# Mamba mixer of a two-layer decoder step on one core: convolution per tile in place, first gate projected at the phase's end, sample work inside the second gate's steps, weights' high parts rounded by ScalarE

## The chip, the cores and the metric

The kernel runs on one core of a Trainium2 chip, as one program. The metric is the time of one execution on the device in microseconds, median of three runs. All matrix products run on TensorE (PE in the profile), the rest on VectorE (DVE), ScalarE (ACT) and GpSimd (POOL); SyncE (SP) only starts the weight transfers.

## What is computed

One step of a two-layer trunk for 1024 prompt tokens and 8 sample tokens (T = 1032 columns, all in float32). Layer 0 is a Mamba-2 mixer and a squared-ReLU MLP, layer 1 differential attention and an MLP. The change concerns the mixer:

```python
zxbcdt = x @ w_in                      # (l, 1024) @ (1024, 6176)
z, xbc, dt_raw = split(zxbcdt)
xbc = silu(causal_conv(xbc, prefix, conv_w, conv_b))   # width 4, per channel
xh, bmat, cmat = split(xbc)            # 32 heads of 64; 8 groups of 128 states
y, h_final = ssd_scan(xh, softplus(dt_raw + dt_bias), -exp(a_log), bmat, cmat, h0)   # chunks of 128
y = (y + d_skip * xh) * silu(z)
y = grouped_rms_norm(y) * norm_g
return y @ w_out, conv_state, h_final
```

The convolution and the scan run over the prompt in order; each of the 8 sample tokens has its own convolution state and its own 64x128 state per head.

## The kernel before, in words

Activations lie transposed: partitions are features, columns are the 1032 tokens. Every product with weights is made of three TensorE passes (high part of the weights by high part of x, high by low, low by high). A weight *unit* is eight 128x128 blocks, 512 KB. SyncE loads units one after the other into two slots of `wraw`; GpSimd splits each one (`split`, L324 to 330): first the high part `wh` (L326, a copy that rounds), then the low part `wl` (L329, a subtraction). It may split unit u when TensorE has begun unit u-1 (`unit_begun`), and TensorE may start unit u when `w_split` says so. A *job* is one output tile of 128x1032, made in three *chunks* of 344 columns, each in one PSUM bank of `jb`; a chunk with all of x is 24 matmuls (L353), a chunk of the output projection is 6. A bank is given back (`bank_free`) by whoever has read it.

The mixer works group by group (8 groups of 4 heads, `project_group` and then `scan_group`; group 0 is written out, groups 1 to 7 are a hardware loop on every engine).

- `project_group` (the *first phase*): four jobs: two tiles of x, one of B, one of C. ScalarE copies each chunk to `pre` (L896) and, scaled and biased, to `ct` (L897), VectorE adds the three other taps there (L1321, and L1323 for the samples), ScalarE takes tanh into `xbc` (L885), VectorE forms the SiLU (L1329). Meanwhile the previous group's result is gated and normed: `gate`, `norm_sums`, `norm_root`, `invert` (whose result TensorE spreads at L415), `norm`, `norm_hi`, `norm_lo`. At the very end VectorE copies `tg`, clears the state `hst` and signals `h_zero` (L1402 to 1406).
- `scan_group`: eight steps, one per 128 tokens. In a step TensorE first does the small products that need no state (L443 to 453), then those with the state (L460, which waits for `h_zero` or for `h_done` of the step before), then *fill*: projection chunks that need nothing of the scan. ScalarE forms exponentials and copies, VectorE the masked decays (L1412 to 1415) and signals `m_ready`. Then TensorE does L481 and L485 and signals `ssd_b`, and VectorE adds up (L1423, L1424) and signals `h_done`.
- The fill is the tables `FILL_FIRST` (group 0) and `FILL`: the two gates z (6 chunks of 24 matmuls) and, from group 1 on, the eight output jobs o of the previous group (24 chunks of 6). Before, a gate chunk z stands in steps 3 to 7 and the o jobs in steps 0 to 2; in group 0, z stands in steps 0, 1, 2, 4, 5, 6. ScalarE takes a z chunk (L956, L853), VectorE the o chunks (L1285), and VectorE forms the gate (L1429).
- The 8 sample states come by DMA to `pre`. After step 2 VectorE decays them (L1434, L1437). In steps 3 to 6 TensorE broadcasts B or C of four samples at the step's end (L499), and VectorE then does `sample_step` (L1389 to 1395) behind `h_done`.

After the mixer the last group is normed and projected with nothing beside it, then come layer norm, MLP, attention and the second MLP, which the change doesn't touch.

Of the kernel before, what the change touches and what calls it, by code (L numbers as in the profile page):

```python
# [23 lines left out]
F32 = mybir.dt.float32  # L24
# [47 lines left out]
FILL_FIRST = {0: (("z", 0, 0),), 1: (("z", 0, 1),), 2: (("z", 0, 2),), 4: (("z", 1, 0),), 5: (("z", 1, 1),), 6: (("z", 1, 2),)}  # L72
# [11 lines left out]
GROUP_ORDER = (0, 1, 2, 3, 4, 5, 6, 7)  # L84
# [36 lines left out]
def program(nc, a, o):  # L121
    with ExitStack() as ctx:
# [3 lines left out]
        def sem(name):  # L126
# [23 lines left out]
        xbc = sb("xbc", [P, 4, T], F32, m)  # L150
        zs = sb("zs", [P, 2, T], F32, m)
        y = sb("y", [P, 2, T], F32, m)
        pre = sb("pre", [P, 2, 4 + T], F32, m)
# [100 lines left out]
        w_split = sem("w_split")  # L254
        unit_begun = sem("unit_begun")
# [4 lines left out]
            conv_done tanh_done xbc_done z_full z_done bc_full bc_used a_hi a_lo h_zero d_full ssd_in ssd_off ssd_b  # L260
# [59 lines left out]
        def _(pool):  # L320
            def split(slot, loaded, begun):
# [7 lines left out]
                nc.gpsimd.tensor_tensor(wl[slot][:], wraw[:, slot], wh[slot][:].bitcast(F32),  # L329
                                        ALU.subtract).then_inc(w_split, 1)  # L330
# [5 lines left out]
            with pool.Fori(1, (UNITS - 1) // 2) as i:  # L336
# [6 lines left out]
        def _(pe):  # L343
# [75 lines left out]
            def project_group(at, n, fin):  # L419
# [4 lines left out]
                jobs(at, 1, KD, xh, xl)  # L424
                if fin:
                    rms_sums(n - 1, "rms_full", "sq_sum", zs[:, 0], 0)
                jobs(at, 1, KD, xh, xl)
                if fin:
                    rms_spread(n - 1, "rms_scale", "rms_inv")
                jobs(at, 1, KD, xh, xl)  # L430

            def scan_group(at, n, out):
# [3 lines left out]
                for c in range(CHUNKS):  # L436
                    cols = slice(c * CHUNK, (c + 1) * CHUNK)

                    pe.wait_ge(s["xbc_done"], 12 * n + 10 + chunk_with(c))
# [23 lines left out]

                    for what, j, *zc in (FILL if out else FILL_FIRST).get(c, ()):
                        if what == "z":
                            if zc[0] == 0:
                                zp = (unit(at), *at.job())
                            chunk_of(zp, zc[0], 0, KD, xh, xl)
                        else:
                            if j == 0:  # L470
                                pe.wait_ge(s["y_lo"], 2 * n)
                            if j % 4 == 0:
                                slot = unit(at)
                            op = (slot, *at.job())
                            for oc in range(NCH):
                                chunk_of(op, oc, j % 4, 2, yh, yl)
# [10 lines left out]
                    if c == S_STEP:  # L487
# [3 lines left out]
                    if S_STEP < c <= S_STEP + 4:  # L491
                        k = c - S_STEP - 1
                        if k:
                            pe.wait_ge(s["bc_used"], 4 * n + k)
                        else:
                            pe.wait_ge(s["dec_ready"], n + 1)
                        for b in range(4):
                            col = SEQ + 4 * (k // 2) + b
                            last = mm(aux[:, 4, b * 128:(b + 1) * 128], xbc[:, 2 + k % 2, col:col + 1].to_broadcast([P, P]),  # L499
                                      ident[:], start=True, stop=True)  # L500
                        last.then_inc(s["bc_full"], 1)
# [309 lines left out]
        def _(act):  # L811
# [42 lines left out]

            def norm_sums(p):
# [17 lines left out]
            def project_group(at, n, fin):  # L873
# [7 lines left out]
                def tanh(x):  # L881

                    t, cols = x // NCH, slice(x % NCH * CW, x % NCH * CW + CW)
                    act.wait_ge(s["conv_done"], 12 * n + x + 1)
                    af(xbc[:, t, cols], ct[:, cols], ACT.Tanh).then_inc(s["tanh_done"], 1)  # L885

                for t in range(4):
                    _, done = at.job()
                    for c in range(NCH):
                        x = NCH * t + c  # L890
# [8 lines left out]
                        if x:  # L899
                            tanh(x - 1)  # L900
                        if x == 0 and fin:
                            norm_sums(n - 1)
                        if x == 0 and not fin:

                            act.wait_ge(s["cs_stored"], 32)
                            load_sums(n)
# [5 lines left out]
                        if x == 7 and fin:  # L912
                            norm_root(n - 1)
                        if x == 10 and fin:
                            norm_hi(n - 1)
                tanh(11)
                act.wait_ge(s["cnew_full"], 4 * n + 4)
                act.dma_start(o["conv_new"][:, bass.ds(n, 1)].rearrange("p a t k -> p (a t) k"), cnew[:]).then_inc(s["cnew_out"], 16)

            def scan_group(at, n, out):  # L920
                act.wait_ge(s["xbc_done"], 12 * n + 12)
                for t in range(2):
# [991 lines left out]
```

## Time and profile before

| what | value |
|---|---|
| median of three runs | 3462.4 us (3460.59 to 3464.64) |
| the profiled execution: time, span | 3463.84 us, 3462.0 us |
| TensorE busy | 3258.8 us, 94% |
| VectorE, ScalarE, GpSimd busy | 2051.5, 952.0, 1016.8 us |
| mean granted clock of TensorE | 0.961 |
| one group of the mixer (groups 1 to 7) | 136.6 us |

The page gives busy time by engine; the window view gives the same for stretches that one chooses; the view of waits says which operation of which engine an idle stretch ended with; the timeline has single operations (start, length, engine, line). The lengths of matmuls overlap, since they are pipelined. Times are microseconds from the start of the span.

### The profile page before, as it was taken

What the parts mean: (1) busy time and instruction counts of PE and PEld (TensorE: products, weight loads), DVE (VectorE), ACT (ScalarE), POOL (GpSimd) and SP (SyncE); (2) the same over time, 40 slices, a digit from 0 to 9 for tenths busy, and PEclk for the clock granted to TensorE, in tenths of its full rate; (3) what the DMA queues carried; (4) which work ended last, traced back from release to release, by engine and by line L of the source; (5) the groups of instructions that cost most, each with busy time, mean ns of one, the idle gap of its engine ahead of it and who ended that gap; (6) DMA issues with size and microseconds to landing.
All of it is one profiled execution on the core that took longest, in us unless ns stands there. A gap on an engine that the chain in (4) does not pass through costs nothing.

```text
span 3462.0 us, 54848 instructions
## 1 busy us (share of the span) xinstructions
PE 3258.8 (94%) x20874; PEld 3115.6 (90%) x20874; DVE 2051.5 (59%) x3129; ACT 952.0 (27%) x2420; POOL 1016.8 (29%) x455
## 2 busy tenths in 40 slices
PE   7899999999998799999999899999986999999997
PEld 7888999989888799999999888888875999999996
DVE  7677677677675863333434856677666733343336
ACT  4334334333343221111110233433433311111112
POOL 3222223232231144333433222222210334333341
PEclk9999999999999799999999899999997999999997
DMA  3111111111110012431111132222210111111111
GB/s 112 52 44 46 52 49 46 44 58 46 43 64 33 19 49 81 140 110 50 44 49 49 36 104 90 85 80 78 73 61 7 43 49 44 49 49 44 49 43 56
DMA packets 86340, 200.86 MB, mean 58 GB/s; under 512 B 9417, under 2 KB 47177, under 8 KB 85617
## 3 DMA queue, kind: packets, MB, share of 16 engines
q1 hardware_dynamic: 35552, 139.54, 11.7%
q10 hardware_dynamic: 50592, 58.37, 5.5%
q8 instruction: 165, 2.70, 0.3%
q14 instruction: 31, 0.25, 0.0%
HBM read 166.86 MB, written 39.60 MB: 60 GB/s over the span
## 4 chain that ended last, share of the span: by engine, by line
issue 61%; PE 21%; POOLq 10%; POOL 6%; SPq 1%; DMA 1%; DVE 0%; ACT 0%; ACTq 0%; DVEq 0%
PE jb L353 20%; POOLq L328 10%; POOL wl L329 6%; SPq L301 1%; DMA wraw<-in_wstream 1%; PE aux L527 0%; ACT acc L1002 0%; DVE acc L1469 0%; POOLq L336 0%; POOLq L325 0%; SPq L278 0%; SPq L284 0%; DVE lnq L1473 0%; ACT lnq L990 0%; PE aux L534 0%
## 5 line engine op out<-in xcount | busy, mean ns | idle before, releaser
L326 POOL TENSOR_TENSOR wh<-wraw,one 128x1024 fp32r<-128x1024 f32 x225 | 457.3, 2032 | 2348.1 <-PE jb L353 1649.7
L353 PE MATMUL jb<-xh,wh 128*128 128x344 f32 x2616 | 846.2, 323 | 26.7 <-issue 16.5
L353 PE MATMUL jb<-xl,wh 128*128 128x344 f32 x2616 | 838.3, 320 | 0.0
L353 PE MATMUL jb<-xh,wl 128*128 128x344 f32 x2616 | 837.9, 320 | 0.0
L329 POOL TENSOR_TENSOR wl<-wraw,wh 128x1024 fp32r<-128x1024 f32 x225 | 559.2, 2485 | 32.0
L1285 DVE TENSOR_TENSOR acc<-jb,acc 128x344 f32<-128x344 f32 x504 | 255.6, 515 | 463.2 <-PE jb L353 458.7
L353 PEld LDWEIGHTS jb<-xh,wh 128*128 128x128 f32 x2616 | 494.0, 189 | 33.3 <-issue 24.4
L353 PEld LDWEIGHTS jb<-xh,wl 128*128 128x128 f32 x2616 | 493.9, 189 | 0.0
L353 PEld LDWEIGHTS jb<-xl,wh 128*128 128x128 f32 x2616 | 493.6, 189 | 0.1
L353 PE MATMUL jb<-hh,wh 128*128 128x344 f32 x1536 | 492.2, 320 | 0.0
L353 PE MATMUL jb<-hl,wh 128*128 128x344 f32 x1536 | 490.9, 320 | 0.0
L353 PE MATMUL jb<-hh,wl 128*128 128x344 f32 x1536 | 490.4, 319 | 0.0
L1036 ACT ACTIVATE rl<-jb 128x344 f32<-128x344 f32 x192 | 87.9, 458 | 1066.0 <-PE jb L353 1039.0
L1526 DVE TENSOR_TENSOR rl<-rl 128x344 f32<-128x344 f32 x192 | 157.8, 822 | 365.4 <-ACT hh L1038 365.2
L353 PEld LDWEIGHTS jb<-hh,wh 128*128 128x128 f32 x1536 | 288.8, 188 | 3.4 <-DVE acc L1285 3.4
L353 PEld LDWEIGHTS jb<-hh,wl 128*128 128x128 f32 x1536 | 288.5, 188 | 0.0
L353 PEld LDWEIGHTS jb<-hl,wh 128*128 128x128 f32 x1536 | 288.1, 188 | 0.0
L1528 DVE TENSOR_TENSOR hl<-rl,hh 128x344 fp32r<-128x344 f32 x192 | 228.8, 1192 | 14.7 <-issue 0.5
L1321 DVE SCALAR_TENSOR_TENSOR ct<-pre,pg,ct 128x344 f32<-128x344 f32 (+1 forms) x288 | 204.4, 712 | 42.5 <-ACT ct L897 24.1
L647 PE MATMUL jb<-xh,wh 128*128 128x344 f32 x504 | 166.8, 331 | 0.0
L647 PE MATMUL jb<-xh,wl 128*128 128x344 f32 x504 | 161.4, 320 | 0.0
L647 PE MATMUL jb<-xl,wh 128*128 128x344 f32 x504 | 160.9, 319 | 0.0
(267 smaller groups left out, 5108.9 us busy)
## 6 DMA issues: line engine op xcount, KB each, us to landing
wraw<-in_wstream SPq DMA_DIRECT2D x225, 512.0 KB, 3.2
pre<-in_state ACTq DMA_DIRECT2D x16, 512.0 KB, 4.2
out_ssm_s<-pre ACTq DMA_DIRECT2D x16, 512.0 KB, 3.2
kgat<-in_cache_k SPq DMA_DIRECT2D x16, 512.0 KB, 5.4
vgat<-in_cache_v SPq DMA_DIRECT2D x16, 512.0 KB, 6.4
past<-kgat ACTq DMA_DIRECT2D x8, 1024.0 KB, 5.6
past<-vgat ACTq DMA_DIRECT2D x8, 1024.0 KB, 5.8
acc<-in_xT SPq DMA_DIRECT2D x8, 516.0 KB, 7.3
```

The costliest lines, as they stand in the source:

```text
L301: pages = [sp.value_load(a["ptab"][0:1, k:k + 1], min_val=0, max_val=PHYS - 1) for k in range(NB * PAGES)]
L326: nc.gpsimd.tensor_tensor(wh[slot][:].rearrange("p k m -> p (k m)"), wraw[:, slot].rearrange("p k m -> p (k m)"), one[:].to_broadcast([P, ...
L328: pool.drain()
L329: nc.gpsimd.tensor_tensor(wl[slot][:], wraw[:, slot], wh[slot][:].bitcast(F32), ALU.subtract).then_inc(w_split, 1)
L353: last = mm(jb[:, c, 0:CW], w[slot][:, j * kt + k], x[:, k, cols], start=(k == 0 and p == 0), stop=(k == kt - 1 and p == 2))
L647: last = mm(jb[:, 2, 0:CW], w[slot][:, k], x[:, k, c * CW:(c + 1) * CW], start=(k == 0 and p == 0), stop=(k == KD - 1 and p == 2))
L1036: af(rl[:, x % 4], jb[:, x % 3, 0:CW], ACT.Relu).then_inc(bank_free[x % 3], 1)
L1285: tt(acc[:, k, cols], jb[:, c, 0:CW], acc[:, k, cols], ALU.add).then_inc(bank_free[c], 1)
L1321: last = stt(ct[:, t0:t1], src[:, 1 + k + t0:1 + k + t1], w(k), ct[:, t0:t1], ALU.mult, ALU.add)
L1526: tt(rl[:, x % 4], rl[:, x % 4], rl[:, x % 4], ALU.mult)
L1528: tt(hl[b][:, j, cols], rl[:, x % 4], f(hh[b][:, j, cols]), ALU.subtract).then_inc(s["h_ready"], 1)
```

## The change

The numbers of rows are as before in the diff's "-" lines. In short:

1. The convolution is added up in `xbc` itself, and tanh goes to `ct`; for the first three tiles it is done for the whole tile (one operation of 1024 columns per tap), for the fourth still in chunks. The samples' taps are multiplied once for all tiles (`sample_taps`). ScalarE no longer waits for each chunk's SiLU before it takes the next chunk; it waits for `y_done` (the previous group's skip term, which reads `xbc`) and, from tile 2 on, for the convolution two tiles back.
2. The first gate z is the fifth job of the first phase. The output jobs' chunks stand in steps 0, 1, 5, 6, 7 (6, 6, 4, 4, 4 chunks), the second gate in steps 2, 3, 4. In group 0 there are no output jobs.
3. `begin_scan` (the clearing of `hst`) stands ahead of the third tile's convolution.
4. The samples: decays are spread in step 0; behind step 1 VectorE forms the first gate and decays the states; the broadcasts of B and C stand in steps 2 to 5 ahead of the fill, and VectorE's sample steps 0, 1, 2 stand between `m_ready` and its sum of the same step, the last one in halves behind steps 5 and 6.
5. The small sums and the spread of the norm (L407, L415) move one chunk into the next tile.
6. For the units of the mixer (2 to 63) ScalarE rounds the high part (`split_next`, in its own queue), GpSimd only makes the low part. SyncE loads the units in the new order.
7. Where `xbc` lies in SBUF.

```diff
-FILL = {0: (("o", 0), ("o", 1)), 1: (("o", 2), ("o", 3), ("o", 4), ("o", 5)), 2: (("o", 6), ("o", 7)),
-        3: (("z", 0, 0),), 4: (("z", 0, 1),), 5: (("z", 0, 2),), 6: (("z", 1, 0), ("z", 1, 1)), 7: (("z", 1, 2),)}
-S_STEP = 2
+O_FILL = {0: range(0, 6), 1: range(6, 12), 5: range(12, 16), 6: range(16, 20), 7: range(20, 24)}
+Z_STEP = 2
+BC_STEP = 2
...
-GROUP_ORDER = (0, 1, 2, 3, 4, 5, 6, 7)
+GROUP_ORDER = (0, 1, 2, 3, 6, 4, 7, 5)
+U_POOL = U_MLP0 - 1
...
-            with pool.Fori(1, (UNITS - 1) // 2) as i:
+            with pool.Fori(1, U_POOL // 2) as i:
+                for k in range(2):
+                    pool.wait_ge(w_hi, 2 * i + (k - 1))
+                    low(k)
+            with pool.Fori(U_POOL // 2, (UNITS - 1) // 2) as i:
...
+            def split_next(at):
+
+                u = at.u + 1
+                at.u = u
+                act.wait_ge(unit_begun, at.i * at.du + u)
+                act.wait_ge(raw_in[u % 2], at.i * (8 * at.du) + 16 * (u // 2 + 1))
+                af(wh[u % 2][:].rearrange("p k m -> p (k m)"), wraw[:, u % 2].rearrange("p k m -> p (k m)"),
+                   ACT.Copy).then_inc(w_hi, 1)
...
-                        if t:
-
-                            act.wait_ge(s["xbc_done"], 12 * n + x - 2)
+                        if c == 0:
+                            split_next(at)
+                        if (t, c) == (0, 0) and fin:
+                            act.wait_ge(s["y_done"], n)
+                        if t >= 2 and c == 0:
+                            act.wait_ge(s["conv_done"], 6 * n + t - 1)
                         act.wait_ge(chunk_full, done + c + 1)
                         af(pre[:, t % 2, 4 + c * CW:4 + (c + 1) * CW], jb[:, c, 0:CW], ACT.Copy)
-                        af(ct[:, cols], jb[:, c, 0:CW], ACT.Identity, scale=pg[:, 4 * t + 3:4 * t + 4],
+                        af(xbc[:, t, cols], jb[:, c, 0:CW], ACT.Identity, scale=pg[:, 4 * t + 3:4 * t + 4],
...
+                sample_taps(n)
+                conv(n, 0, at.job()[0])
+                if fin:
+                    invert(n - 1, "rms_sqrt", "rms_inv")
+                silu(n, 0)
+                conv(n, 1, at.job()[0])
+                if fin:
+                    norm(n - 1)
+                silu(n, 1)
+                if fin:
+                    norm_lo(n - 1)
+                begin_scan(n, fin)
+                conv(n, 2, at.job()[0])
+                silu(n, 2)
+                credits, _ = at.job()
+                for c in range(NCH):
+                    conv(n, 3, credits, c)
+                    if c:
+                        silu(n, 3, c - 1)
+                silu(n, 3, NCH - 1)
...
+                    if c == BC_STEP - 1:
+                        gates(n, 0)
+                        scale_states(n)
+                    if c in (BC_STEP + 3, BC_STEP + 4):
+                        sample_step(n, 3, (c - BC_STEP - 3,))
+                gates(n, 1)
```

The order on VectorE, in the loop over groups 1 to 7, between step 2's sum and step 3's (names: `y` the scan's output, `hst` the state, `dm` the decays, `pre` here the sample states, `st` a scratch tile), before:

```order
L1424 TENSOR_TENSOR hst<-aux,hst 128x256
L1432 REGISTER_ALU
L1433 ISA [waits dec_ready]
L1434 TENSOR_TENSOR xdt<-xbc,dts 128x16 [waits s_in]
L1437 TENSOR_TENSOR pre<-pre,dec 128x1024 x2
L1410 REGISTER_ALU
L1412 TENSOR_TENSOR y<-aux,e 128x2x128 [waits e2_ready,ssd_off]
L1413 TENSOR_TENSOR hst<-hst,tg 128x256
L1415 TENSOR_TENSOR dm<-dm,aux 128x512 [waits e_ready]
L1423 TENSOR_TENSOR y<-aux,y 128x2x128 [waits ssd_b]
L1424 TENSOR_TENSOR hst<-aux,hst 128x256
```

And now the same engine between step 1's sum and step 2's:

```order
L1492 SCALAR_TENSOR_TENSOR zs<-ct,zs 128x1032 [waits z_full]
L1462 REGISTER_ALU
L1463 ISA [waits dec_ready]
L1464 TENSOR_TENSOR xdt<-xbc,dts 128x16 [waits s_in]
L1467 TENSOR_TENSOR pre<-pre,dec 128x1024 x2
...
L1505 TENSOR_TENSOR dm<-dm,aux 128x512 [waits e_ready]
L1473 REGISTER_ALU
L1477 TENSOR_TENSOR st<-aux,xdt 128x512 [waits bc_full]
L1479 TENSOR_TENSOR pre<-pre,st 128x512
L1477 TENSOR_TENSOR st<-aux,xdt 128x512
L1479 TENSOR_TENSOR pre<-pre,st 128x512
L1516 TENSOR_TENSOR y<-aux,y 128x2x128 [waits ssd_b]
```

The gate, the decay of the states and the first sample step now all stand between one sum and the next.

On ScalarE, at the end of step 2 (`bt` is the last copy of a step, `dm` the first exponential of the next), now:

```order
L999 ACTIVATE bt<-aux 128x128 [waits m_ready]
L875 REGISTER_ALU
L876 REGISTER_ALU [waits unit_begun]
L877 ACTIVATE wh<-wraw 128x1024 [waits raw_in0]
L964 ISA [waits z_done]
L965 ACTIVATE ct<-jb 128x344 [waits chunk_full]
L869 ACTIVATE zs<-jb 128x344 [waits chunk_full]
L987 ACTIVATE dm<-aux 128x512 [waits d_full]
```

The rounding of the next unit stands right behind `bt`, which waits for the same `m_ready` that releases VectorE's sample step.

On VectorE at the end of the first phase, before (the last SiLUs, then the state):

```order
L1329 SCALAR_TENSOR_TENSOR xbc<-xbc,ct 128x344 [waits tanh_done]
L1402 ISA
L1402 COPY tg<-tok 128x128
L1405 MEMSET hst 128x256 [waits h_out]
L1410 ISA
L1412 TENSOR_TENSOR y<-aux,e 128x2x128 [waits e2_ready,ssd_off]
```

And now the state's clearing, which stands ahead of the third tile's taps:

```order
L1418 TENSOR_TENSOR yl<-y,yh 128x1032 [waits y_hi] x2
L1421 ISA
L1421 COPY tg<-tok 128x128
L1424 MEMSET hst 128x256 [waits h_out]
L1370 REGISTER_ALU
L1377 SCALAR_TENSOR_TENSOR xbc<-pre,pg,xbc 128x1024 [waits bank_free2]
L1377 SCALAR_TENSOR_TENSOR xbc<-pre,pg,xbc 128x1024 x2
```

`h_zero` is signalled ahead of two convolutions instead of behind all of them.

## Rows read from the trace of the kernel before

**Rows 1.** The page, busy time of each engine (share of the span) x instructions.
```profile
PE 3258.8 (94%) x20874; PEld 3115.6 (90%) x20874; DVE 2051.5 (59%) x3129; ACT 952.0 (27%) x2420; POOL 1016.8 (29%) x455
```

**Rows 2.** Busy time by stage: one group; us, then each engine's busy us, PEclk.
```profile
415.20:551.80 136.60, 128.75 (x863) 123.14 (x863) 98.86 (x159) 52.45 (x150) 38.80 (x16) 0.98 0.14 49
```

**Rows 3.** What TensorE waited for in 552:689 (total us, times, longest).
```profile
PE aux L460 <- DVEq L1406: 4.0, 1, 4.0
PE jb L353 <- issue: 1.7, 1, 1.7
PE aux L415 <- DVEq L1342: 1.3, 1, 1.3
PE jb L353 <- ACT ct L897: 0.5, 1, 0.5
```

**Rows 4.** TensorE, step 0: L460 of group 0; of group 4 fill matmuls 1 and 19.
```profile
88.93 0.71 PE L460 MATMUL aux<-xbc,hst 128*128 128x128 f32 x4 [2.64 <-DVEq L1406]
...
620.40 0.63 PE L353 MATMUL jb<-yh,wh 128*128 128x344 f32 x1
...
625.64 0.31 PE L353 MATMUL jb<-yh,wh 128*128 128x344 f32 x1
```

**Rows 5.** Short windows around two waits; the granted clock is PEclk.
```profile
90.00:92.00 2.00, 2.00 (x9) 2.00 (x8) 1.67 (x3) 1.86 (x9) 1.86 (x2) 0.50 0.94 338
562.00:564.00 2.00, 2.00 (x13) 2.00 (x14) 1.87 (x2) 0.00 (x0) 1.52 (x1) 1.00 0.95 367
621.00:623.00 2.00, 2.00 (x9) 2.00 (x8) 1.86 (x2) 1.68 (x9) 1.88 (x1) 0.50 0.96 346
```

**Rows 6.** VectorE at the end of group 4's first phase.
```profile
617.88 1.16 DVE L1329 SCALAR_TENSOR_TENSOR xbc<-xbc,ct 128x344 f32<-128x344 f32 x2
```

**Rows 7.** TensorE and VectorE at the end of step 2 and in step 3 of group 0.
```profile
109.04 0.66 PE L481 MATMUL aux<-dm,xs 128*64 128x128 f32 x8
...
110.31 0.39 PE L443 MATMUL aux<-mbx 128*128 128x512 bf16 x1
...
111.24 1.23 DVE L1429 SCALAR_TENSOR_TENSOR zs<-ct,zs 128x1032 f32<-128x1032 f32 x1
...
111.96 0.61 PE L460 MATMUL aux<-xbc,hst 128*128 128x128 f32 x4
...
115.93 0.68 DVE L1415 TENSOR_TENSOR dm<-dm,aux 128x512 f32<-128x512 f32 x1
...
116.70 0.70 PE L481 MATMUL aux<-dm,xs 128*64 128x128 f32 x6 [4.13 <-DVEq L1416]
```

**Rows 8.** VectorE in group 0: a sample step, and the next operation.
```profile
120.50 0.69 DVE L1389 TENSOR_TENSOR st<-aux,xdt 128x512 f32<-128x512 f32 x1 [0.95 <-PE aux L499]
...
123.74 0.42 DVE L1412 TENSOR_TENSOR y<-aux,e 128x256 f32<-128x256 f32 x1 [0.23 <-issue]
```

**Rows 9.** VectorE and GpSimd at the same time, group 4, steps 1 and 6.
```profile
637.87 1.90 POOL L326 TENSOR_TENSOR wh<-wraw,one 128x1024 fp32r<-128x1024 f32 x1 [12.34 <-PE jb L353]
638.61 0.52 DVE L1285 TENSOR_TENSOR acc<-jb,acc 128x344 f32<-128x344 f32 x1 [0.42 <-PE jb L353]
...
680.24 2.42 POOL L326 TENSOR_TENSOR wh<-wraw,one 128x1024 fp32r<-128x1024 f32 x1 [18.92 <-PE jb L353]
681.76 1.46 DVE L1391 TENSOR_TENSOR pre<-pre,st 128x512 f32<-128x512 f32 x1
```

**Rows 10.** Starts of groups 4 and 0, end of group 7, one rounding by ScalarE.
```profile
562.63 6.18 DVE L1443 SCALAR_TENSOR_TENSOR y<-xbc,pg,y 128x1032 f32<-128x1032 f32 x2
...
564.52 3.21 POOL L329 TENSOR_TENSOR wl<-wraw,wh 128x1024 fp32r<-128x1024 f32 x1
...
1108.81 2.50 DVE L1443 SCALAR_TENSOR_TENSOR y<-xbc,pg,y 128x1032 f32<-128x1032 f32 x2
...
14.55 1.06 ACT L820 ACTIVATE xh<-acc 128x1032 fp32r<-128x1032 f32 x1 [0.22 <-DMA acc<-in_xT]
...
47.79 0.62 PE L353 MATMUL jb<-xh,wh 128*128 128x344 f32 x1 [4.03 <-ACT ct L897]
```

More of the change, by code:

```diff
@@ L254, in program @@
         w_split = sem("w_split")
+        w_hi = sem("w_hi")
         unit_begun = sem("unit_begun")
@@ L462, in scan_group @@
                     last.then_inc(s["ssd_off"], 1)
[L464 to L468, printed above, removed]
-                        else:
[L470 to L473, printed above, removed]
+                    k = c - BC_STEP
+                    if 0 <= k < 4:
+                        if k:
+                            pe.wait_ge(s["bc_used"], 4 * n + k)
+                        else:
+                            pe.wait_ge(s["dec_ready"], n + 1)
+                        for b in range(4):
+                            col = SEQ + 4 * (k // 2) + b
+                            last = mm(aux[:, 4, b * 128:(b + 1) * 128], xbc[:, 2 + k % 2, col:col + 1].to_broadcast([P, P]),
+                                      ident[:], start=True, stop=True)
+                        last.then_inc(s["bc_full"], 1)
+                    z = c - Z_STEP
+                    if 0 <= z < NCH:
+                        if z == 0:
+                            zp = (unit(at), *at.job())
+                        chunk_of(zp, z, 0, KD, xh, xl)
+                    for q in O_FILL.get(c, ()) if out else ():
+                        j, oc = divmod(q, NCH)
+                        if q == 0:
+                            pe.wait_ge(s["y_lo"], 2 * n)
+                        if q % (4 * NCH) == 0:
+                            slot = unit(at)
+                        if oc == 0:
                             op = (slot, *at.job())
-                            for oc in range(NCH):
-                                chunk_of(op, oc, j % 4, 2, yh, yl)
+                        chunk_of(op, oc, j % 4, 2, yh, yl)
                     pe.wait_ge(s["m_ready"], 8 * n + c + 1)
@@ L490, in scan_group @@
                         last.then_inc(s["bcs_full"], 1)
[L491 to L501, printed above, removed]
             at = Place(J_MIX, U_MIX)
@@ L1353, in norm_lo, with begin_scan @@
                     tt(yl[:, t], y[:, t], f(yh[:, t]), ALU.subtract).then_inc(s["y_lo"], 1)
+            def begin_scan(n, fin):
+                nc.vector.tensor_copy(tg[:], tok[:, :, :, bass.ds(n * R, R)])
+                if fin:
+                    dve.wait_ge(s["h_out"], 16 * n)
+                nc.vector.memset(hst[:], 0.0)
+                drain().then_inc(s["h_zero"], 1)
             def project_group(at, n, fin):
@@ L1380, in _, with scale_states, sample_step @@
             b4 = lambda ap: ap.unsqueeze(2).to_broadcast([P, 4, P])
-            def sample_step(n, k):
+            def scale_states(n):
+                dve.wait_ge(s["dec_ready"], n + 1)
+                dve.wait_ge(s["s_in"], 32 * n + 32)
+                tt(xdt[:], xbc[:, 0:2, SEQ:T], dts[:], ALU.mult)
+                for t in range(2):
+                    sv = pre[:, t, 4:4 + SEQ].rearrange("p (b n) -> p b n", b=NB)
+                    tt(sv, sv, dec[:, t].unsqueeze(2).to_broadcast([P, NB, P]), ALU.mult)
+                drain()
+            def sample_step(n, k, tiles=(0, 1)):
                 b0 = 4 * (k // 2)
                 dve.wait_ge(s["bc_full"], 4 * n + k + 1)
-                for t in range(2):
+                for t in tiles:
                     sv = v4(pre[:, t, 4 + b0 * P:4 + (b0 + 4) * P])
@@ L1396, in sample_step, with gates @@
                     drain()
-                if k == 2:
-                    drain().then_inc(s["s_new"], 1)
-                drain().then_inc(s["bc_used"], 1)
-            def scan_group(at, n, out):
-                nc.vector.tensor_copy(tg[:], tok[:, :, :, bass.ds(n * R, R)])
-                if out:
-                    dve.wait_ge(s["h_out"], 16 * n)
-                nc.vector.memset(hst[:], 0.0)
-                drain().then_inc(s["h_zero"], 1)
+                if 1 in tiles:
+                    if k == 2:
+                        drain().then_inc(s["s_new"], 1)
+                    drain().then_inc(s["bc_used"], 1)
+            def gates(n, t):
+                dve.wait_ge(s["z_full"], 2 * n + t + 1)
+                stt(zs[:, t], ct[:], 1.0, zs[:, t], ALU.add, ALU.mult)
+                drain().then_inc(s["z_done"], 1)
+            def scan_group(at, n, out):
+                at.job()
                 for c in range(CHUNKS):
@@ L1416, in scan_group @@
                     drain().then_inc(s["m_ready"], 1)
-                    for what, j, *zc in (FILL if out else FILL_FIRST).get(c, ()):
-                        if what == "o":
-                            add_job(at, j)
-                        elif zc[0] == 0:
-                            at.job()
+                    if c == Z_STEP:
+                        at.job()
+                    if 0 <= c - BC_STEP < 3:
+                        sample_step(n, c - BC_STEP)
+                    for q in O_FILL.get(c, ()) if out else ():
+                        if q % NCH == 0:
+                            _, done = at.job()
+                        add_chunk(done, q // NCH, q % NCH)
                     dve.wait_ge(s["ssd_b"], x + 1)
```

194 lines of the change are left out of this document (102 added, 92 removed).

## Prediction

> **What bounds the kernel now.** I read the page's first part first: TensorE is busy 3258.8 of 3462.0 us, VectorE and ScalarE far less [rows 1]. So only an idle or slow stretch of TensorE can be won. The window view then gives the mixer's groups: one takes 136.60 us, of which TensorE is busy 128.75, and VectorE 98.86, ScalarE 52.45, GpSimd 38.80 [rows 2]. Seven groups alike, so what is won in one is won seven times. The view of waits for one group tells what the idle 7.8 us are [rows 3]: 4.0 us where L460, the first product with the state, waits for `h_zero` (L1406); 1.7 us of issue at the loop's turn, which nothing in the change touches; 1.3 us where the norm's spread waits for the reciprocal; 0.5 us where a bank of `jb` comes back late from ScalarE.
>
> The longest wait costs more than its length. Behind it the granted clock is at the lower level, 0.50 of 2.4 GHz: 9 projection matmuls in 2 us against 13 at full clock [rows 5]. The timeline has 18 of them between 620.40 and 625.64, 5.24 us [rows 4]; at 13 in 2 us they take 2.8. So this wait costs 4.0 + 2.4 = 6.4 us a group. Behind the 1.7 us at the loop's turn the clock stays at 1.00 (562:564), behind the 4.0 us it doesn't [rows 5].
>
> The cause of the 4.0 us: the last SiLUs end at 617.88 + 1.16 = 619.04 [rows 6], and only then is the state cleared, while TensorE has had nothing to do for most of 4.0 us.
>
> **The change part by part.**
>
> *First gate at the phase's end.* One job is 72 matmuls, 11.1 us at 13 in 2 us. TensorE now has it behind the last convolved tile, so the chain of ScalarE's copy, three taps, tanh and SiLU, which outlasted the last projection by more than the 4.0 us, lies wholly under it. `h_zero` is given before the third tile's convolution. The 4.0 us go, and with them the 2.4 us of slow clock: 6.4 us.
>
> *Convolution per tile, sums and spread one chunk later.* ScalarE's taking of a chunk no longer waits for SiLUs, and the reciprocal now stands behind the first tile's convolution instead of after eight chunks; from the second tile's squares to the spread TensorE has almost a tile (11 us). A tap of 1024 columns costs about the 1.23 us of L1429 (1032 columns, two SBUF inputs) [rows 7]; three make 3.7 us a tile. The 1.3 and the 0.5 us go: 1.8 us. If VectorE fell behind by a whole tile they would come back; I keep that for the range.
>
> *High parts on ScalarE.* A rounding costs 1.06 us there (L820, 1032 columns) [rows 10]; ScalarE is idle 84 of 136.6 us [rows 2], eight roundings a group are 8.5 us. It takes about 2 us away from GpSimd per unit, and with them VectorE's delays: VectorE's L1443 took 6.18 us for two while GpSimd worked, and 2.50 with GpSimd idle [rows 10]. At the group's start the unit of the second tile now waits for ScalarE, which waits for `pg_ready`, behind the gate and two L1443. In sum: the gate can start 0.9 us after `ssd_b` (110.31 to 111.24 [rows 7]), takes 1.23, two L1443 take 2.50, and I put 1.3 for the small copies and the loop's turn: 5.9 us. Then 1.06 and 2.4 to 3.2 for the low part (3.21 in [rows 10]): the unit is there 9.4 to 10.2 us behind `ssd_b`. TensorE needs it after 1.7 + 11.1 = 12.8 us. Cover 2.6 us, cost nothing; if ScalarE were more than that late, each us costs seven.
>
> *Sample work in steps 1 to 6.* This is where I expect a new wait. Step 3 of group 0 before has the very sequence that now stands behind step 1: sum, gate, decay of the states, then y, `hst`, `dm` [rows 7]. From the step's first matmul (110.31) to L481 (116.70) are 6.4 us. Step 2 now offers TensorE about 2.0 us of small products, 1.0 of broadcasts and a z chunk of 24 matmuls (3.7): 6.7 us. (Small products: 110.31 to L460's start at 111.96 and a third of a us.) So L481 is just covered. But then VectorE has a sample step to do before its sum. A sample step takes from 120.50 to the next operation at 123.74, 3.2 us [rows 8]. `dm` ends at 116.61, 6.3 us behind the step's start [rows 7]; 0.2 of issue and 3.2 make 9.7; the sum's two operations, 0.9 with their signal, make 10.6. Step 2 lasts 6.7 + 1.3 (L481 at 109.04 to the next step at 110.31) = 8.0 us on TensorE, and step 3 asks for `h_done` 1.65 us after its start (110.31 to 111.96 in the same step), at 9.65. That is a wait of about 0.95 us.
>
> It grows by GpSimd. ScalarE's rounding of the next unit stands right behind `bt` of step 2, which is released by the same `m_ready`: it ends at about 7.7 us, and GpSimd's low part runs from 7.8 to 10.2. An operation of VectorE with two SBUF inputs that meets one of GpSimd waits for its end: L1391 (`pre` plus `st`) started at 681.76 and took 1.46 instead of 0.69 us, to 683.22, while GpSimd's ran to 682.66; L1285, with PSUM as one input, kept 0.52 us under a GpSimd operation [rows 9]. The second L1391 of the sample step is due at 8.8 us and is held until 10.2: it ends near 10.75 instead of 9.5. The wait at L460 of step 3 becomes 2.2 us. I take 2.2, with bounds of 0.95 (not held) and 2.2 + 1.9 (below).
>
> The Trainium skill, "GPSIMD Engine Reference", section Key points, says that GpSimd shares its SBUF interfaces with VectorE and contends with VectorE's instructions that have two SBUF inputs. By this rule the trace agrees: L1391 is held and L1285 is not; by it the sum has 2.2 us and not 0.95 at this place.
>
> Steps 3 and 4 have no gate and no decay: `m_ready` comes near 4 us, the sample step ends near 7, `ssd_b` at 8. The halves behind steps 5 and 6 delay the next y by 0.5 us, hidden by fill. Steps 0 and 1 keep 6 chunks of 6 matmuls.
>
> *Group 0.* The second tile started at 47.79, released by ScalarE's L897 [rows 10]; ScalarE now rounds first (1.06) and GpSimd subtracts (2.4), 2.5 us later than before. It gains the wait at the phase's end, 2.6 us [rows 4], and some 1.8 of slow clock (0.50 in 90:92 [rows 5]). Five of its steps are now without fill instead of two. One without fill and without VectorE's extra work lasts about 5.1 us (`dm` done about 3.8 us after the start when VectorE is free, then 1.3), against 7.0 with fill; the projections themselves are the same number. Five times 1.9 us of idling are 9.5, against about 4.1 in each of two steps before (the one before L481 in [rows 7]); 2.5 - 4.4 + 9.5 - 8.2 + 2.2 is 1.6, and I put 1 us longer, and up to 6 if the clock falls in these steps.
>
> **The sum.** A group: 4.0 + 2.4 + 1.3 + 0.5 - 2.2 = 6.0 us less. Seven groups: 42. Group 0: 1 more. The last group's norm, MLP and attention: nothing. 42 - 1 = 41 us. The profiled execution took 3463.84 us (span 3462.0), 1.4 above the median; 41 less than the median of 3462.4 is 3421.4 us. I forecast 3421.
>
> **The rivals.**
>
> A. *Clean steps.* VectorE isn't held (GpSimd starts later, or the sample step is shorter), the wait in step 3 is 0 to 0.95 us. Gain 7.3 to 8.2 a group, 51 to 57, less 1: 3408. For it: VectorE is relieved by eight GpSimd operations a group. Against: the same arithmetic that hides L481 leaves no room behind it. Chance 0.18.
>
> B. *The new wait brings the slow clock.* Group 0's wait of 2.6 us [rows 4] was followed by 0.50 (90:92), the loop's 1.7 us was not (562:564) [rows 5]. 2.2 lies between. It would cost some 3.7 us at half clock, 1.9 a group, and more in group 0: gain 4.1 x 7 - 4 = 25: 3437. Chance 0.24. The Trainium skill, "TensorE: Matmul & The Clock Gate", What's actually happening, says that the throttled state is the default and activity releases it. It speaks against thinning out group 0's steps, too; the rows show the same for single waits only.
>
> C. *The roundings come late, and the kernel is slower.* ScalarE's queue is in order; if at the group's start `pg_ready` or the store of the states holds it 2.6 + 6.0 = 8.6 us longer than worked out, the gain is gone, and beyond that the kernel is slower. At 10 us it would be 7 x 1.4 + 1 = 11 us slower: 3473. For it: the rounding now stands behind waits for VectorE and for `s_out`; against: none of them ends late enough in the rows. Chance of ending slower 0.06.
>
> D. *The change doesn't do what it says:* taps in whole tiles start only when all three chunks are there, so the chain of two tiles lengthens, the last SiLU ends behind the gate job (11.1 us), and L443 or ScalarE's gate copies wait there. The 4.0 us come back in part, with the clock: gain 0 to 2 us a group: about 3455. Against: VectorE has 37.7 us idle a group. Chance 0.06.
>
> **How the numbers follow.** My forecast, 3412 to 3428, has 0.46. A has 0.18, B 0.24, C and D 0.12. The range from 3404 to 3442 takes in A but its best end, and B; it leaves out C and D and a tail of A and B. Within 0.2% is about what a measurement tells from no change (7 us). Faster by more: 0.91, same 0.03, slower 0.06.
>
> **What would show it.** Right: no wait at L460 for `h_zero`, no window of 0.50 in step 0, a group of 130 to 131 us, a wait for `h_done` of 2 us in step 3 with VectorE's second `pre<-pre,st` longer than its first. A: a group near 129. B: windows of 0.50 in step 3, 132 to 133. C: projection matmuls that wait for GpSimd's `wl` or its release at the second tile. D: waits at L443 or at the first o chunk. Wrong would be above all a VectorE order whose holds by GpSimd fall on the taps of the last tile, which I have not timed one by one.

## The result, and the profile after

The changed kernel takes 3447.69 us (median of five runs, 3447.12 to 3451.71) against 3462.77 for the kernel before, measured beside it; the ratio is 0.9957, 95% interval 0.9945 to 0.9968. It is faster, but by 15 us and not by the 41 I had forecast, and the time lies above my range.

The page after, its first part: TensorE is busy as long as before [rows 1], VectorE 64 us less, GpSimd 140 us less.

```profile
PE 3256.9 (95%) x20874; PEld 3112.3 (90%) x20874; DVE 1987.6 (58%) x2897; ACT 1004.8 (29%) x2434; POOL 877.1 (25%) x393
```

Windows cut at the last product of a group show where the 17 us between the two profiled spans (3462.0 and 3445.3) were won. First the kernel before: group 0 with what precedes it, group 1, groups 2 to 7, the rest; then the same for the changed kernel. The first column after the window is its length, the number behind the brackets the granted clock.

```profile
0.00:152.24 152.24, 122.50 (x773) 115.84 (x774) 104.07 (x154) 65.89 (x166) 37.62 (x21) 0.95 0.23 80
152.24:287.10 134.86, 129.40 (x862) 124.07 (x861) 97.51 (x158) 52.49 (x149) 37.39 (x16) 0.97 0.14 47
287.10:1106.46 819.36, 772.45 (x5172) 738.79 (x5172) 592.93 (x954) 314.91 (x894) 232.77 (x96) 0.98 0.14 49
1106.46:3462.00 2355.54, 2234.47 (x14069) 2136.89 (x14068) 1257.02 (x1863) 518.68 (x1211) 708.97 (x322) 0.96 0.18 60
```

```profile
0.00:150.19 150.19, 120.73 (x773) 113.71 (x774) 95.31 (x124) 70.26 (x166) 25.45 (x15) 0.95 0.23 81
150.19:279.51 129.32, 126.59 (x862) 120.87 (x861) 90.81 (x130) 59.36 (x151) 19.42 (x8) 0.99 0.16 55
279.51:1090.61 811.10, 776.21 (x5173) 741.94 (x5172) 544.24 (x780) 356.57 (x906) 122.68 (x48) 0.97 0.15 49
1090.61:3445.30 2354.69, 2233.36 (x14068) 2135.79 (x14068) 1257.28 (x1863) 518.59 (x1211) 709.61 (x322) 0.96 0.19 60
```

Group 1 gained 5.5 us, close to the 6.0 I had worked out. Groups 2 to 7 gained 8.3 us together, 1.4 each (136.56 to 135.18). What groups 2 to 7 have and group 1 has not is the loop's turn ahead of them: group 0 is written out, so TensorE runs into group 1 without a jump. (They differ in the clock in step 3 as well, which comes last in this section.) What TensorE waited for in group 4, to set beside the four rows of before [rows 3]:

```profile
PE jb L361 <- issue: 3.6, 1, 3.6
PE aux L474 <- DVEq L1518: 2.4, 1, 2.4
```

The waits for `h_zero`, for the norm's spread and for a bank are gone. The wait of 2.4 us for `h_done` in step 3 is the one I had forecast (L474 is L460 of before). The other is the loop's turn, the jump from the end of the loop's body back to its start, which had 1.7 us in [rows 3] and has 3.6 now. The timeline of TensorE at the turn from group 4 to group 5, and the clock behind two turns (in [rows 5] it was 1.00 there, with 13 products in 2 us):

```profile
683.13 0.66 PE L508 MATMUL aux<-dm,xs 128*64 128x128 f32 x8
683.71 0.70 PE L512 MATMUL aux<-xe,bt 128*128 128x256 f32 x2
...
687.97 0.50 PE L361 MATMUL jb<-xh,wh 128*128 128x344 f32 x1 [3.56 <-issue]
```

```profile
419.00:421.00 2.00, 1.95 (x7) 1.96 (x8) 1.37 (x4) 0.00 (x0) 0.00 (x0) 0.50 0.22 49
552.00:554.00 2.00, 2.00 (x7) 2.00 (x8) 1.46 (x3) 0.00 (x0) 0.00 (x0) 0.50 0.19 49
```

The six turns took 1.76, 2.14, 1.69, 1.92, 1.97 and 1.98 us before, and 3.46, 3.66, 3.42, 3.56, 2.97 and 3.62 now. No releaser is named, so the wait isn't for another engine's semaphore. The DMA view tells what it is. It is cut here round the turn, before (558 to 562) and after (684 to 686), each in 40 slices:

```profile
DMA  0000000000000500000000000000098998989979
...
q10 hardware_dynamic: 107, 0.44, 27.4%
q8 instruction: 1, 0.02, 1.4%
```

```profile
DMA  9995999979959952020002001009000000000000
...
q10 hardware_dynamic: 93, 0.32, 40.3%
q8 instruction: 1, 0.02, 2.7%
```

The single packet of kind "instruction" is the lone 5 at 559.3 us (the fourteenth digit) and the lone 9 at 685.35 (the twenty-eighth). A digit counts a packet where it begins; the packet itself takes 0.9 us in both (1.4% of 16 engines over 4 us, 2.7% over 2 us). I take it for the block of TensorE's program that the jump needs, since TensorE's going on keeps to it: in all 66 turns of the eleven traces TensorE goes on 1.6 to 1.8 us behind its end. Before, it begins 0.3 us behind the start of the last small products (559.00), and TensorE goes on 2.6 us behind that, at 561.98. Now it begins 2.2 us behind their start (683.13), and TensorE again goes on 2.6 us behind that. What fills the slices ahead of it is the store of the sample states: two DMAs of 512 KB, 1 MB from `pre` in all. ScalarE issued it at 560.07 before, behind the gate's chunk of step 7, so it ran behind the fetch (first fence below, with TensorE's next product); with the output chunks in step 7, ScalarE has nothing to take there, issues the store at 681.36, and the store runs from 682.2 to 684.9, over the jump.

```profile
560.07 0.84 ACTq L968 DMA_DIRECT2D out_ssm_s<-pre  x2
...
561.98 0.42 PE L353 MATMUL jb<-xh,wh 128*128 128x344 f32 x1 [1.69 <-issue]
```

```profile
681.28 0.28 ACT L999 ACTIVATE bt<-aux 128x128 f32<-128x128 f32 x1 [0.52 <-DVEq L1506]
681.36 0.85 ACTq L1023 DMA_DIRECT2D out_ssm_s<-pre  x2
```

The Trainium skill, "Advanced Engine Details and Errata", ISA Cache, says that instructions are held in lines of 16 KB, 256 instructions. The trace agrees with the size: each packet of kind "instruction" above has 0.02 MB.

The new wait in step 3, on VectorE and GpSimd in group 4: the first `pre<-pre,st` takes 0.69 us, the second, under GpSimd's low part, 1.93.

```profile
639.95 0.69 DVE L1479 TENSOR_TENSOR pre<-pre,st 128x512 f32<-128x512 f32 x1
...
641.49 1.93 DVE L1479 TENSOR_TENSOR pre<-pre,st 128x512 f32<-128x512 f32 x1
...
643.93 0.41 DVE L1517 TENSOR_TENSOR hst<-aux,hst 128x256 f32<-128x256 f32 x1
```

```profile
640.35 2.53 POOL L323 TENSOR_TENSOR wl<-wraw,wh 128x1024 fp32r<-128x1024 f32 x1 [17.77 <-ACT wh L877]
```

And the clock behind that wait, in groups 3 and 4:

```profile
512.00:514.00 2.00, 2.00 (x18) 2.00 (x17) 1.65 (x4) 0.28 (x1) 0.00 (x0) 1.00 0.26 102
...
645.00:647.00 2.00, 2.00 (x12) 2.00 (x11) 1.31 (x3) 0.00 (x0) 0.00 (x0) 0.50 0.27 109
```

The same wait was followed by the upper level of the clock in group 3 and by the lower one in group 4. Group 3 lasted 133.1 us and group 4 135.9, each with half clock behind its turn, so the difference of 2.7 us is about what the lower level behind the step-3 wait costs. Of groups 2 to 7 only group 3 was spared; the other five lasted 135.6 on average, 2.5 more than group 3.

### The profile page after: what moved, and what is told of

Read it like the earlier page. It is cut to its first block, busy times and chain, and to the rows that moved or that the text cites. A ratio compares the mean times of both kernels' runs of the same rounds, so it can differ in the third digit from the quotient of the medians.

```text
span 3445.3 us, 54395 instructions
## 1 busy us (share of the span) xinstructions
PE 3256.9 (95%) x20874; PEld 3112.3 (90%) x20874; DVE 1987.6 (58%) x2897; ACT 1004.8 (29%) x2434; POOL 877.1 (25%) x393
## 4 chain that ended last, share of the span: by engine, by line
PE 47%; issue 38%; POOLq 6%; POOL 4%; DVE 3%; DVEq 1%; SPq 1%; ACT 1%; DMA 0%; ACTq 0%
PE jb L361 40%; POOLq L333 6%; POOL wl L323 4%; PE aux L512 1%; PE aux L508 1%; SPq L302 1%; PE aux L474 1%; PE aux L486 1%; DVE pre L1479 1%; PE aux L460 0%; PE aux L543 0%; PE aux L423 0%; PE aux L415 0%; DMA wraw<-in_wstream 0%; DVEq L1307 0%
## 5 line engine op out<-in xcount | busy, mean ns | idle before, releaser
L331 POOL TENSOR_TENSOR wh<-wraw,one 128x1024 fp32r<-128x1024 f32 x163 | 317.3, 1947 | 1576.2 <-PE jb L361 876.2
L1377 DVE SCALAR_TENSOR_TENSOR xbc<-pre,pg,xbc 128x1024 f32<-128x1024 f32 (+2 forms) x144 | 182.0, 1268 | 56.9 <-ACT xbc L934 49.4
```

Source lines behind the costliest of these rows:

```text
L1377: last = stt(dst[:, t0:t1], src[:, 1 + k + t0:1 + k + t1], w(k), dst[:, t0:t1], ALU.mult, ALU.add)
```

## The experiments

All are timed against the kernel before on the same chip, in five rounds. "Changed" is the changed kernel, at a ratio of 0.9957.

### 1. The store one step earlier

```diff
-                    if c == 7:
+                    if c == 6:
                         act.wait_ge(s["s_new"], n + 1)
```

> The changed kernel; only the store of the sample states (512 KB, two issues by ScalarE) stands in step 6 instead of step 7. Theory T1: at a group's end TensorE jumps back in its program and must fetch its instructions by DMA; in the changed kernel this store keeps the DMA engines full from 682.2 to 684.9 us, over the jump (last product ends 684.41), and the fetch lands only behind it. Then the gap at the loop's turn goes from 3.0 to 3.7 us back to 1.5 to 2.1 us, no window of 0.50 follows it, and six turns give 6 x (1.7 + 1.6) = 20 us: 3428 us. Rival T2: the gap has grown because the last fill is made of short output chunks, each waiting for its bank, so that TensorE's sequencer is not ahead of its products at the jump; then the gap stays at 3.4 us and the time at 3447 us.

(The 512 KB are the size of each of the two DMAs.) Measured: 3431.42 us, ratio 0.9902 (0.9887 to 0.9917); the changed kernel's interval lies wholly above. The turns take 1.63, 1.62, 2.02, 1.64, 2.00 and 1.63 us. The DMA view from 678 to 682, over the turn from group 4 to 5, has the fetch alone, at 679.6, 0.2 us behind L508's start, and TensorE goes on 2.7 us later:

```profile
DMA  0000000000000000600000000000000000000000
...
DMA packets 1, 0.02 MB, mean 4 GB/s; under 512 B 0, under 2 KB 0, under 8 KB 0
```

```profile
679.43 0.66 PE L508 MATMUL aux<-dm,xs 128*64 128x128 f32 x8
...
682.36 0.42 PE L361 MATMUL jb<-xh,wh 128*128 128x344 f32 x1 [1.64 <-issue]
```

The fill is the same output chunks, so T2 falls. The gain is 16 us by the medians, 19 by the ratios; the six turns hold 10 of them, at 1.7 us each. The other half of T1 missed: I expected no half clock behind the turn, and behind all six the granted clock fell to 0.50 within about a microsecond, here behind the turn above:

```profile
683.00:685.00 2.00, 2.00 (x9) 2.00 (x8) 1.93 (x2) 0.00 (x0) 0.00 (x0) 0.50 0.23 51
```

These turns are as long as those of the kernel before (1.69 to 2.14 us), behind which it stayed at 1.00 six times. Behind the step-3 wait it fell to 0.50 in all seven groups.

### 2 and 3. The store over the fetch, in the kernel before

```diff
+                    if c == 7:
+                        act.wait_ge(s["s_new"], n + 1)
+                        for t in range(2):
+                            act.dma_start(o["ssm_s"][:, bass.ds(2 * n + t, 1)].rearrange("p a b n -> p (a b) n"),
+                                          pre[:, t, 4:4 + SEQ].rearrange("p (b n) -> p b n", b=NB)).then_inc(s["s_out"], 16)
                     act.wait_ge(s["m_ready"], x + 1)
                     af(bt[:], aux[:, 2, 0:128], ACT.Copy).then_inc(s["bt_ready"], 1)
```

> The kernel before; only the store of the sample states is issued in step 7 ahead of ScalarE's wait for m_ready instead of behind the gate's chunk (about 3 us earlier, so that it fills the DMA engines over TensorE's jump as in the changed kernel). T1: the gap at the loop's turn goes from 1.7 to 2.1 us to about 3.1 us or more, six times, with up to 1.6 us of slow clock behind each: 3471 to 3481 us. T2: no change, 3462 us.

Measured: 3462.89 us, ratio 0.9998 (0.9989 to 1.0007). It missed its aim: ScalarE's queue issued the store at 690.41, it was over at 693.8, and the fetch began alone at 694.8, 0.3 us behind L481's start of 694.43. It tells nothing of T1 beyond this: a store that is over just ahead of the fetch leaves the turns about as they were (1.71 to 2.23 us). Behind five of the six the clock fell to 0.50 within 3 us, where the kernel before had 1.00, and the time didn't change. So the next has the same lines behind `bt` instead of ahead of its wait.

> The kernel before; the store of the sample states stands in step 7 right behind bt, ahead of the gate's chunk. In the second experiment it was over (693.8 us) before TensorE's instruction fetch (694.6), so that one decided nothing; here it runs about from 694.4 to 697.1 us of that group, over the fetch. T1 (the fetch waits behind the store): the gap at the loop's turn goes from 1.7 to 2.1 us to 3.0 to 3.6 us, at six turns, with 1.6 us of slow clock behind each: 3473 to 3484 us. T2 (the kind of fill sets the gap): no change, 3463 us.

Measured: 3477.85 us, ratio 1.0038 (1.0025 to 1.0052): slower by 13 us, and the six turns take 3.20, 3.24, 3.17, 3.15, 3.17 and 3.21 us. TensorE at one of them, and the fetch in the DMA view from 704.7 to 704.9:

```profile
702.97 0.66 PE L481 MATMUL aux<-dm,xs 128*64 128x128 f32 x8
...
707.41 0.65 PE L353 MATMUL jb<-xh,wh 128*128 128x344 f32 x1 [3.15 <-issue]
```

```profile
q10 hardware_dynamic: 19, 0.07, 89.7%
q8 instruction: 1, 0.02, 27.5%
```

The fetch began 1.8 us behind L481's start, among the store's packets, and TensorE went on 2.6 us later; it didn't wait for the whole store. This kernel has gate chunks in step 7 and nothing of the change: that a store over the jump lengthens the turn is shown from the other side too. The turns hold 8 of the 13 us. Behind all six the clock fell to 0.50; in the same groups the 1.3 us at the norm's spread went, and TensorE waited 1.8 us for the last tile's SiLU instead, at the first product of step 0. What these make together, and why that wait came, stays open.

### 4. The first gate formed behind step 0

```diff
+                    if c == 0:
+                        gates(n, 0)
                     if c == BC_STEP - 1:
-                        gates(n, 0)
                         scale_states(n)
```

> The changed kernel; only VectorE's forming of the first gate stands behind step 0 instead of behind step 1. It takes 1.4 us out of what lies between the sums of steps 1 and 2. Theory: the wait for h_done in step 3 goes from 2.4 to about 1.0 us, what is left being the hold of the second pre<-pre,st by GpSimd; the half clock behind it goes too: 7 x (1.4 + 0.9) = 16 us: 3432 us. If only the wait goes and the clock was not due to it, 3438 us. Rival: the gate behind step 0 delays the next y and the wait appears in step 1: no gain, 3447 us.

Measured: 3428.27 us, ratio 0.9899 (0.9884 to 0.9914), 4 us below what I expected with the clock. The wait for `h_done` is 0.9 us in each group, and the clock is 1.00 behind it in all seven:

```profile
635.14 0.71 PE L474 MATMUL aux<-xbc,hst 128*128 128x128 f32 x4 [0.94 <-DVEq L1518]
```

```profile
636.00:638.00 2.00, 2.00 (x16) 2.00 (x15) 1.81 (x4) 0.54 (x3) 0.00 (x0) 1.00 0.15 61
...
676.00:678.00 2.00, 2.00 (x7) 2.00 (x8) 1.38 (x3) 0.00 (x0) 0.00 (x0) 0.50 0.24 49
```

The last row is the turn, untouched: 3.61 us and half clock. So the two losses are apart from each other.

### 5 and 6. GpSimd's low part out of the sample step's way

First the rounding in step 2 behind the gate's first chunk instead of ahead of it:

```diff
                             _, done = at.job()
-                            split_next(at)
                             act.wait_ge(s["z_done"], 2 * n + 1)
                         gates(1, z, done)
+                        if z == 0:
+                            split_next(at)
```

> The changed kernel; only ScalarE's rounding of the second gate's next unit stands behind its taking of the gate's first chunk instead of ahead of it, so GpSimd's low part runs about 2 us later, behind VectorE's sample step. Theory: the second pre<-pre,st takes 0.69 instead of 1.93 us and the wait for h_done in step 3 goes from 2.4 to 1.1 us: 7 x 1.2 = 9 us, and up to 6 us more by the clock: 3438 us (3432 with the clock). Rival: it was not GpSimd that made it long: no change, 3447 us. Or ScalarE's exponentials of step 3 come 0.8 us later and eat it: 3444 us.

Measured: 3457.51 us, ratio 0.9981 (0.9972 to 0.9990), 8 to 10 us slower than the changed kernel. The gate's chunk had long been there, so the rounding came only 0.7 us later, and the low part still met the same operation, for longer:

```profile
650.21 2.36 POOL L323 TENSOR_TENSOR wl<-wraw,wh 128x1024 fp32r<-128x1024 f32 x1 [18.47 <-ACT wh L877]
...
650.64 2.47 DVE L1480 TENSOR_TENSOR pre<-pre,st 128x512 f32<-128x512 f32 x1
```

The wait became 2.92 us. I had placed the edit wrongly; what it does show is that the operation ends 0.5 us behind GpSimd's, wherever that ends (653.11 and 652.57 here, 643.42 and 642.88 in the changed kernel). So the rounding was put into step 3 (`if z == 1` ahead of `gates(1, z, done)`):

> The changed kernel; only ScalarE's rounding of the unit that stood in step 2 stands in step 3, behind that step's bt (in the fourth experiment it came only 0.8 us later and held VectorE longer). Theory: the second pre<-pre,st of the sample step takes 0.69 us instead of 1.93, the wait for h_done in step 3 goes from 2.4 to 1.1 us, and with it the half clock behind it where there was any: 7 x (1.2 to 2.1) us: 3433 to 3439 us. Rival: the hold has another cause, and the wait stays at 2.4 us: 3448 us.

Measured: 3430.02 us, ratio 0.9903 (0.9886 to 0.9919), 3 us below the range that I expected. The second `pre<-pre,st` takes 0.69 us, the wait is 1.13 us in each of the seven groups, and the clock behind it is 1.00. Here are both:

```profile
634.91 0.69 DVE L1480 TENSOR_TENSOR pre<-pre,st 128x512 f32<-128x512 f32 x1
```

```profile
636.61 0.71 PE L474 MATMUL aux<-xbc,hst 128*128 128x128 f32 x4 [1.13 <-DVEq L1519]
```

### 7. The state cleared at the phase's end again

`begin_scan` moved from ahead of the third tile's convolution to behind the last SiLU.

> The changed kernel; only begin_scan (tg, the clearing of hst, h_zero) stands at the end of the first phase again, behind the last SiLU. Theory: the gate's job of 11.1 us covers the whole chain, so h_zero comes in time from either place: 3447 us, no wait at L474 in step 0. Rival: the earlier clearing is what removed the 4.0 us: 7 x 4.0 to 6.4 us slower, 3475 to 3492 us.

Measured: 3451.83 us, ratio 0.9959 (0.9945 to 0.9972), the same as the changed kernel. The clearing ended at 613.0, and L474 began at 617.94 without a wait, 4.9 us to spare; VectorE, then TensorE:

```profile
612.73 0.27 DVE L1424 MEMSET hst<- 128x256 f32 x1
...
617.94 0.61 PE L474 MATMUL aux<-xbc,hst 128*128 128x128 f32 x4
```

So it wasn't the earlier clearing that removed the 4.0 us. That it is the gate's job in the phase follows from the order on TensorE; that job was not moved by itself.

### 8. High parts by GpSimd again

GpSimd's loop calls `split` for both slots, and `split_next` only counts:

```diff
-                    pool.wait_ge(w_hi, 2 * i + (k - 1))
-                    low(k)
+                split(0, 16 * i + 16, 2 * i)
+                split(1, 16 * i + 16, 2 * i + 1)
...
-                act.wait_ge(raw_in[u % 2], at.i * (8 * at.du) + 16 * (u // 2 + 1))
-                af(wh[u % 2][:].rearrange("p k m -> p (k m)"), wraw[:, u % 2].rearrange("p k m -> p (k m)"),
-                   ACT.Copy).then_inc(w_hi, 1)
```

> The changed kernel; only the high parts are rounded by GpSimd again, as before the change. Theory: it is worth something, since GpSimd now works 4.3 us per unit instead of 2.4 and holds VectorE in more places (the taps, hst times tg in step 2, so that m_ready comes 1 to 2 us late where the fill covers it by 0.3 us only): 5 to 20 us slower than the changed kernel, 3453 to 3468 us. Rival: these parts were hidden before too, and the rounding on ScalarE gains nothing: 3447 us, or 3445 us since group 0's second tile need not wait for ScalarE.

Measured: 3462.47 us, ratio 0.9990 (0.9981 to 0.9999): 15 us above the changed kernel's median, 11 us by the ratios, most of its gain. In step 2 of group 4, `hst` times `tg` takes 1.92 us instead of 0.41, and L507 (L508 of the changed kernel) waits for `m_ready`:

```profile
647.19 3.14 POOL L323 TENSOR_TENSOR wl<-wraw,wh 128x1024 fp32r<-128x1024 f32 x1
...
648.69 1.92 DVE L1498 TENSOR_TENSOR hst<-hst,tg 128x256 f32<-128x256 f32 x1
...
651.29 0.81 PE L507 MATMUL aux<-dm,xs 128*64 128x128 f32 x8 [3.08 <-DVEq L1501]
```

This wait of 3.1 us comes in each of the seven groups, and one of 1.0 us for a bank among the output chunks ahead of it; the 2.4 us in step 3 are gone in turn. That is 1.7 us more of waiting a group.

### 9. All three

The store in step 6, the gate behind step 0, the rounding in step 3.

> The changed kernel with three edits: the store of the sample states in step 6 (as in the first experiment, 16 us), the first gate formed behind step 0 (as in the third, 19 us), and ScalarE's rounding of the next unit in step 3, behind the bt of that step, instead of in step 2, so that GpSimd's low part meets only operations of VectorE with one SBUF input or one input in PSUM. Theory: nothing holds pre<-pre,st, the last wait of 0.9 us for h_done goes (7 x 0.94 = 6.6 us, and 1 to 2 us of clock), the gains add: about 3405 us. Rival: moved only 0.8 us in the fourth experiment it held VectorE longer; if the low part now meets hst<-hst,tg of step 4 or if the unit comes late, 3412 us or more.

Measured: 3400.72 us (3395.87 to 3404.8), ratio 0.9817 (0.9804 to 0.9831): 64 us below the kernel before, the fastest here, and 4 us below what I expected. In the loop's groups no wait of TensorE for another engine is left in the scan; the windows of groups 4 and 5 with the clock in them, TensorE's waits from 530 to 660, which hold the turns ahead of both, and the clock behind each of the two:

```profile
529.66:656.78 127.12, 125.55 (x863) 120.06 (x862) 89.52 (x130) 59.33 (x151) 20.35 (x8) 1.00 0.15 53
656.78:785.46 128.68, 127.12 (x863) 121.63 (x862) 89.49 (x130) 59.44 (x151) 20.31 (x8) 0.99 0.15 52
```

```profile
PE jb L361 <- issue: 3.1, 2, 1.6
```

```profile
532.00:534.00 2.00, 2.00 (x15) 2.00 (x14) 1.99 (x2) 0.00 (x0) 0.00 (x0) 1.00 0.17 45
659.00:661.00 2.00, 2.00 (x9) 2.00 (x8) 1.87 (x3) 0.00 (x0) 0.00 (x0) 0.50 0.20 45
```

Two turns of 1.57 and 1.56 us, one with full clock behind it and one with half, and the groups differ by 1.56 us: that is what half clock behind a turn costs. Of the six turns (1.64, 1.98, 1.57, 1.56, 1.58 and 1.91 us) those ahead of groups 3, 5 and 7 were followed by 0.50, and the groups take 127.1 to 127.2 us with full clock and 128.7 to 129.1 with half.

## Why the prediction was wrong

**What held.** The 4.0, 1.3 and 0.5 us of [rows 3] are gone, and so is the half clock behind the first. Their size comes out about right, a little low: in the last experiment groups 2 to 7 take 128.04 us each (768.23 for six) against 136.56, 8.5 less, though three of them pay for half clock behind the turn. The three that don't take 127.1 to 127.2, 9.4 less, of which 0.3 are shorter turns. So the four terms are worth 9.1; mine make 8.2. Which of them was too small no run shows. The new wait in step 3 was forecast as 2.2 us with a second `pre<-pre,st` longer than the first, and is 2.4, with 1.93 against 0.69. Experiments 4 to 6 show both of its causes one by one: 1.4 us are the gate, 1.2 us are GpSimd's hold. The roundings are in time, so rival C did not come, and neither did D.

**The step that failed** is one clause: 1.7 us of issue at the loop's turn, "which nothing in the change touches". The change never touches the jump, but it touches what the DMA engines do during it. Taking the gate chunks out of step 7 let ScalarE issue a store of 1 MB about 3 us earlier in relation to the jump, on top of the fetch. I followed the order of the queues for VectorE's work and for the roundings, and rival C had the store as something that could hold ScalarE; the store was not itself moved in the code, so I didn't ask when it would now start and what it would run beside. The turns grew by 1.5 us on average (1.91 to 3.45), and behind all six the clock now fell, which costs 1.6 us more by the last experiment. That is 3.1 us in each of six groups. The 1.5 us are the store's, by experiments 1 and 3. The cause of the fall of the clock stays open: in experiment 1 it fell behind turns of 1.6 to 2.0 us too, in the kernel before it never did behind such turns, in experiment 2 it did behind five of six, in the last experiment behind three of six.

**The second miss was a choice.** Whether 2.2 us of waiting bring the lower clock I left open, and took it as the less likely (rival B, 0.24). It came behind five of the six waits of groups 2 to 7, at 2.5 us each (these five groups against group 3), where B had 1.9; in all 2.0 us a group.

**The sum anew.** For groups 2 to 7, from the 9.1 us that the last experiment gives: 9.1 - 2.4 (wait in step 3) - 2.0 (its clock) - 1.5 (turn) - 1.6 (its clock) = 1.6 us; measured is 1.4. Group 1, without a turn and with the clock at 1.00 behind its wait, gained 5.5 of the forecast 6.0.

**Group 0** was put 1 us longer and is 2.1 us shorter with what precedes it (152.24 to 150.19). Its five steps without fill wait 0.6 to 2.0 us for `m_ready`, 1.5 on average, where I had put 1.9 us of idling, and the second tile starts at 48.80 us, 1.0 us later than before and not 2.5.

**High parts on ScalarE** I put at nothing gained, though I wrote that VectorE's delays would go with them. By experiment 8 they are worth 11 to 15 us, most of the net gain of the change. They don't add to my terms: without them the wait for `m_ready` in step 2 comes, which the sum had as just covered.

## What to carry to other kernels

When work is moved, ask of each DMA that stands behind it in a queue when it will now start, and what it will run beside; here a store of 1 MB over a loop's turn made the turn 1.3 to 1.5 us longer. A wait that the view calls "issue" and that recurs at a loop's turn is not a constant: look in the DMA view for the packet of kind instruction and for what fills the DMA engines around it. And price an idle stretch of some 2 us on TensorE with and without the fall of its clock: behind stretches of the same length the rows here show either level.

## What the runs showed of the hardware

- In the turns shown, TensorE goes on 2.6 to 2.8 us behind the beginning of the packet with its block: 559.3 to 561.98, 685.35 to 687.97, 679.6 to 682.36. The packet begins 0.2 to 0.3 us behind the start of the last small products where the DMA engines are free, and 1.8 to 2.2 us behind it under a store; it takes 0.9 us either way. The Trainium skill, "DMA: Bandwidth & Descriptors", Queues, rings and completion order, says that each engine takes turns between its queues, packet by packet. By that one would expect a fetch with a queue of its own to pass between a store's packets; here the store cost 1.5 us in a turn, and with the measurement deciding, a fetch isn't safe from a store. The time is lost before the packet begins; what holds it there (the way to the DMA engine, or its turn at it) no row shows.
- In the changed kernel the same wait of 2.37 us was followed by a granted clock of 1.00 in groups 1 and 3 and by 0.50 to 0.74 over the next 2 us in the others. Waits of 0.9 and 1.1 us in the same place were followed by 1.00 in all seven groups.
- Turns of 1.56 to 2.14 us were followed by 1.00 six times out of six in the kernel before and three times out of six in the last experiment; in its other three turns and in all six of experiment 1 a fall to 0.50 followed.
